# Low parts of some weights: from a subtraction on GpSimd to a DMA that adds

### Which function is being tuned?

```python
def _swiglu(hn, w_gate, w_up, w_down):
    return (jax.nn.silu(hn @ w_gate) * (hn @ w_up)) @ w_down      # 1024 -> 2816 -> 1024
...
    h = h + _mixer(...)          # proj = xn @ w_in ... @ w_out
    h = h + _cross_attn(...)     # hn @ w_xq, mn @ w_xk, mn @ w_xv ... @ w_xo
    h = h + _swiglu(...)
```

### What was edited?

For GpSimd's slots ScalarE writes the rounded weights twice, once as they are into the high part and once negated (`scale=-1.0`) into the place of the low part. GpSimd then no longer computes: it issues a DMA that adds the raw slot to what lies there. Each such DMA waits for the one before it. TensorE and the loads wait for its landing under the same event as before.

```diff
                     do(WHI[:, ring(n), :], RAW[:, n % RAW_SLOTS, :], ACT.Copy).then_inc(
                         *inc("w_hi_made", ("w_hi", n)))
+                    if lo_on_pool(n):
+                        do(WLO[:, ring(n), :], RAW[:, n % RAW_SLOTS, :], ACT.Copy, scale=-1.0).then_inc(
+                            *inc("w_minus_hi_made", ("w_minus_hi", n)))
                     done[0] += 1
...
             def lo_part(n):
                 if lo_on_pool(n):
-                    pool.wait_ge(*at(("w_hi", n)))
-                    g.tensor_tensor(WLO[:, ring(n), :], RAW[:, n % RAW_SLOTS, :],
-                                    WHI[:, ring(n), :].bitcast(F32), ALU.subtract).then_inc(
-                        *inc("w_lo_pool", ("w_lo", n)))
+                    pool.wait_ge(*at(("w_minus_hi", n)))
+                    if sig.counts.get("w_lo_added"):
+                        pool.wait_ge(*last("w_lo_added"))
+                    g.dma_start(WLO[:, ring(n), :], RAW[:, n % RAW_SLOTS, :], accum_op=ALU.add).then_inc(
+                        *inc("w_lo_added", ("w_lo", n), by=16))
```

### What does the profiler show before the change?

One profiled execution on the slowest core, in us unless ns is written; L12 is line 12 of the kernel. 1 busy time (PEld: TensorE's weight loads), 2 busy tenths in 40 slices (PEclk: granted clock), 3 DMA queues, 4 the chain that ended last, 5 costly groups with the idle time before them and its releaser, 6 DMA issues.

```text
span 1229.1 us, 24075 instructions
## 1 busy us (share of the span) xinstructions
PE 1186.0 (97%) x9808; PEld 1112.7 (91%) x9808; DVE 812.3 (66%) x1440; ACT 656.3 (53%) x1128; POOL 233.2 (19%) x158
## 2 busy tenths in 40 slices
PE   7999999899999999999999999999999989999997
PEld 5888789899999999898888999999888868999997
DVE  4897766654644544667866767677655577777776
ACT  3346446654544444555556555555655556555554
POOL 4030000111123223021010232322212100323230
PEclk9999899999999999999999999999999999999999
DMA  8333334534565666533343565555443342655651
GB/s 328 128 122 103 120 106 143 166 104 146 186 192 182 189 176 187 154 121 121 121 138 121 155 188 185 177 189 171 159 133 117 125 137 86 190 187 174 192 178 42
DMA packets 51661, 188.60 MB, mean 153 GB/s; under 512 B 5728, under 2 KB 5856, under 8 KB 51040
## 3 DMA queue, kind: packets, MB, share of 16 engines
q1 hardware_dynamic: 51552, 187.07, 48.1%
HBM read 186.00 MB, written 1.05 MB: 152 GB/s over the span
## 4 chain that ended last, share of the span: by engine, by line
PE 80%; DVE 8%; ACT 6%; issue 4%; DMA 0%; POOL 0%; DVEq 0%; SPq 0%; ACTq 0%
PE banks L465 60%; PE banks L495 7%; ACT w_hi L1172 3%; DVE w_lo L1733 2%; PE banks L538 1%; PE banks L967 1%; DVE h L2160 1%; PE banks L523 1%; PE banks L981 1%; ACT squares L1188 1%; PE banks L586 1%; PE banks L947 1%; PE banks L884 1%; PE banks L861 1%; DMA w_raw<-in_weights 0%
## 5 line engine op out<-in xcount | busy, mean ns | idle before, releaser
L465 PE MATMUL banks<-a_hi,w_hi 128*128 128x256 f32 x1432 | 411.4, 287 | 9.2 <-DVE a_lo L1745 5.6
L1172 ACT ACTIVATE w_hi<-w_raw 128x1024 fp32r<-128x1024 f32 x313 | 328.7, 1051 | 155.6 <-PE banks L465 155.3
L465 PE MATMUL banks<-a_lo,w_hi 128*128 128x256 f32 x1432 | 405.1, 283 | 0.0
L465 PE MATMUL banks<-a_hi,w_lo 128*128 128x256 f32 x1432 | 405.0, 283 | 0.0
L2550 POOL TENSOR_TENSOR w_lo<-w_raw,w_hi 128x1024 fp32r<-128x1024 f32 x85 | 207.4, 2440 | 846.5 <-ACT w_hi L1172 846.5
L1733 DVE TENSOR_TENSOR w_lo<-w_raw,w_hi 128x1024 fp32r<-128x1024 f32 x228 | 280.0, 1229 | 84.3 <-ACT w_hi L1172 83.9
L465 PEld LDWEIGHTS banks<-a_hi,w_hi 128*128 128x128 f32 x1432 | 274.5, 192 | 13.6 <-DVE a_lo L1745 7.7
L465 PEld LDWEIGHTS banks<-a_lo,w_hi 128*128 128x128 f32 x1432 | 274.6, 192 | 0.4
L465 PEld LDWEIGHTS banks<-a_hi,w_lo 128*128 128x128 f32 x1432 | 274.5, 192 | 0.0
L465 PE MATMUL banks<-b_hi,w_hi 128*128 128x256 f32 x880 | 253.9, 289 | 10.0 <-DVE b_lo L2323 3.4
L465 PE MATMUL banks<-b_lo,w_hi 128*128 128x256 f32 x880 | 248.9, 283 | 0.0
(11 more groups left out here) (388 smaller groups left out, 1324.1 us busy)
## 6 DMA issues: line engine op xcount, KB each, us to landing
w_raw<-in_weights SPq DMA_DIRECT2D x342, 512.0 KB, 3.6
arena<-in_mem SPq DMA_DIRECT2D x2, 1024.0 KB, 8.9
h<-in_x SPq DMA_DIRECT2D x1, 1024.0 KB, 5.1
early<-in_mem SPq DMA_DIRECT2D x1, 1024.0 KB, 14.3
out_h<-h SPq DMA_DIRECT2D x4, 256.0 KB, 2.6
cons<-in_cons SPq DMA_DIRECT2D x1, 546.0 KB, 7.6
arena<-in_late SPq DMA_DIRECT2D x1, 448.0 KB, 4.2
pars<-in_pars SPq DMA_DIRECT2D x1, 290.5 KB, 3.0
```

What stands on the lines that cost most here:

```text
L465: ins = mm(out, l, r, start=start and n == 0, stop=stop and n == 2, skip_group_check=check)
L1172: do(WHI[:, ring(n), :], RAW[:, n % RAW_SLOTS, :], ACT.Copy).then_inc(*inc("w_hi_made", ("w_hi", n)))
```

### How fast was the old version?

| | |
|---|---|
| time, median of 3 runs | 1231.95 us (1230.72 to 1232.1) |
| profiled execution | 1230.85 us, span 1229.1 us |
| TensorE matmul busy | 1186.0 us (97%) |
| TensorE weight load busy | 1112.7 us |
| VectorE busy | 812.3 us (66%) |
| ScalarE busy | 656.3 us (53%) |
| GpSimd busy | 233.2 us (19%) |
| granted TensorE clock, mean | 0.995 of full |
| DMA | 188.60 MB, mean 153 GB/s, 48.1% of 16 engines' span |

### What was expected?

TensorE was taken to bound the kernel, busy for 1186.0 of 1229.1 us. Forecast: 1232 + 162 (feed-forward blocks) + 38 (other 25 parts) - 2 (gain) = 1430 us, 8 in 10 between 1310 and 1600.

### What happened to the run time?

The kernel now needs 16.3% more time.

The changed kernel takes 1431.23 us (median of 4 runs, 1426.95 to 1437.75), the kernel before 1231.34 us beside it: a ratio of 1.163 (95% interval 1.160 to 1.165), 200 us slower. The profiled execution took 1431.55 us, span 1429.8 us; TensorE's granted clock was 0.960 of full in its mean, against 0.995 before.

The account below looks back on a forecast made before the run.

Parts of the forecast that it names:

- the landing: In GpSimd's slots: time until the adding DMA has landed, estimated at 5 us, from a load's 3.6 us as floor.
- the ring: Three split slots, refilled by ScalarE after TensorE leaves; TensorE returns 5.76 us later, with 0.95 us to spare.
- every microsecond of landing: Over the 85 parts, each microsecond more or less was worth 85 us; at 3.6 us the sum was about 80 us.
- 2.7 us on each of 60 gate slots: Feed-forward blocks, 60 of 85 parts: each gate slot comes 2.7 us late, 162 us in all.
- one slot's timing: Gate slot starting at 729.61: place free at about 723.85, DMA can start at about 727.3, must land within 2.3 us.
- The other 25 parts: Outside the feed-forward blocks: 1.1 + 1.05 + 0.1 + 5 us against 5.76, so 1.5 us each, 38 us.
- The gain: VectorE no longer slowed beside GpSimd, which had held TensorE up for 6.7 us: at most some 5 us back.
- The way to the other side: Adding DMA lands in about 2.3 us and is hidden: 1227 us; chances 0.03 faster, 0.02 within 0.2%.

### Why was the prediction right, and what in its sum was not?

**The cause.** 200 us were added because a DMA with a long landing was put into a loop without slack. Parts of weights lie in three places used in turn. TensorE frees a place, ScalarE rounds into it, and TensorE is back two slots, 5.76 us, later. After the change, the gate slot itself, ScalarE's two passes and the landing follow each other, and in the second feed-forward block one turn takes 11.07 us instead of 8.64. With the addition put back on GpSimd (2.4 us), the second pass kept, the kernel took 1265.7 us: 166 us of the 200 go with the DMA. The 34 us that stay come with the second pass, which moves GpSimd's operation onto one of VectorE's in the second and third block. With a plain copy in the place of the adding DMA, so that these low parts hold other numbers, it took 1287.6 us: 144 us of the 200 come with the adding as such, which makes the landing 4.5 instead of 2.9 us. With the second ScalarE pass left out and the adding DMA kept, again with other numbers in these low parts, it took 1347.2 us, 84 us less. These shares overlap and do not add up: taking any term out of the same loop also removes pauses and low clock.

**Direction and mechanism: right.** The prediction said that the ring has only 0.95 us to spare, that the landing stands in it, and that every microsecond of landing is worth 85 us. The copy's 1.6 us less were worth 144 us, and the pass's 0.95 us were worth 84 us: 88 us for each microsecond in both. That this is so near to 85 is in part luck, since low clock went with the time in both runs (TensorE stood at half clock for 116 us in the changed kernel, for 41 and 44 us in these two) and 13 of the 85 parts make TensorE wait for nothing.

**Time: right, 1430 forecast and 1431 measured, but by luck, as its misses cancel.** The landing was estimated at 5 us, with a load's 3.6 us as the floor; it took 4.5, and the copy's 2.9 us show that 3.6 was no floor. At 4.5 us the prediction's own sum gives about 160 us and not 200. It put 2.7 us on each of 60 gate slots, 162 us in all. The loop's own turns give less: 2.43 us more per turn in the second and third block (11.07 against 8.64), and in the first only 1.5 us (10.13 against 8.64), where ScalarE does not stand behind VectorE's work on the gate slot before it rounds. That is 40 x 2.43 + 20 x 1.49 = 127 us. The steps that failed in this sum are the landing, set 0.5 us too long, and one slot's timing, read in one block, carried over to all three; what stood in for them is the next term.

**What the sum lacked: TensorE's clock.** Before, the granted clock was half in three stretches of the trace, 14.8 us together; after, in 31, 116 us together. In the second block its mean is 0.94, with pauses of about 2.2 us before every third slot, while in the first, with pauses of about 1.3 us, it stays at 1.00 (busy us of each engine, the granted clock, DMA share, GB/s; first block, then second):

```profile
345.00:540.00 195.00, 167.68 (x1364) 164.38 (x1363) 79.56 (x121) 90.60 (x117) 16.33 (x19) 1.00 0.71 204
757.00:968.00 211.00, 171.04 (x1295) 167.92 (x1294) 105.60 (x180) 102.60 (x145) 15.47 (x18) 0.94 0.61 180
```

At half clock, 1.2 instead of 2.4 GHz, a gate slot takes up to 1.5 us longer, and it is a term of the loop. Of the second block's 19 turns the nine with a stretch at half clock took 12.3 to 13.0 us, and nine of the other ten took 11.0 to 11.1. Nineteen turns of 11.07 us would be 210.3 us and took 223.7, so the second and third block lost about 28 us in 40 turns, nearly all of it in turns with low clock. With the pauses of these two blocks partly filled by 16 extra matmuls before each such slot, the second ran at a clock of 1.00 and the kernel took 1411.5 us, 20 us less although TensorE had more to do. 127 + 28 us, and a few us of uneven turns in the first block, make the 160 that were measured.

**The other 25 parts: the total right, its parts not.** 1.5 us each, 38 us, were forecast; some 40 us lie outside the feed-forward blocks. But TensorE waited for only 12 of these 25 parts, 3.0 us each and 36 us together, and for the other 13 not at all. What part of the 40 us is clock was not separated.

**The gain: right, and small.** VectorE is no longer held up: the operation of the feed-forward blocks that took up to 1.65 us beside GpSimd, 0.67 in the mean, now takes 0.49 at most. TensorE's waits for the low parts of activations fell from 6.7 to 2.2 us. The Trainium skill, SBUF — State Buffer, section "SBUF: two separate sides", says that the port pair that GpSimd and VectorE share is an exclusive lock, which whichever starts first holds for its whole instruction. By that, a VectorE operation with two SBUF inputs that comes second waits for the whole of a GpSimd operation that reads SBUF, and the traces agree: with the addition put back on GpSimd behind ScalarE's two passes, a VectorE operation of 0.49 us that started 0.45 us after GpSimd's took 2.23 us and ended 0.3 us after it.

**The way to the other side did not open.** The prediction named one way to no loss at all, an adding DMA that lands in about 2.3 us and is hidden by the ring. Even the plain copy took 2.9, and the kernel with it was still 4.4% slower than before. The Trainium skill, DMA: Bandwidth & Descriptors, section "Anatomy of one DMA — SWDGE (gpsimd) path", gives 2.0 us plus the bytes over 436 GB/s for a DMA issued from GpSimd, an estimate of 3.2 us here; the copy's measured 2.9 us agree roughly, the adding DMA's 4.5 us do not, and the measured figures stand. Taking that figure for the adding DMA would have missed by 1.3 us a part.

### What carries over to other kernels?

Before moving a step to a DMA because its engine is idle elsewhere, find the loop that the step is in: when its place comes free, when the consumer is back, and what else stands between. A DMA's landing is the term that counts there; one that adds must be timed as such, not as a copy, and at the moment at which it will run, as loads beside it can double it (4.5 us alone, 7.6 us in the median when a fourth place let it run beside the loads). Pauses of 2 us on TensorE can cost twice, the second time through the clock, so read the granted clock by stage when a wait grows.

### What did the runs show of the hardware?

- A 4 KB packet of a DMA that adds SBUF to SBUF took 340 ns in the median, one that copies 176 ns, a 4 KB packet of the weights' loads 159 ns. For 512 KB the landing was 4.5 against 2.9 us.
- GpSimd was busy for 0.86 us to issue the adding DMA and 0.53 us for the copy.
- The landing of the adding DMA was steady when mostly alone (4.5 us both least and median) and grew to as much as 9.9 us beside loads. With over 700 KB of loads beside it, its first packet came 4.3 us after the issue in the median instead of 1.4 us.
- Pauses of some 2.2 us before every third slot had a stretch of 3.4 us at half clock behind them in 18 of the 38 turns of two blocks; behind pauses of 1.3 us, in the first block, there was none.
- A VectorE operation of 0.49 us with two SBUF inputs took 2.23 us when it started 0.45 us into a GpSimd operation of 2.40 us.
